# RWKV keys kept unnormalised: the reciprocal squared norm moves into the Gram mask and the eviction of the inverse products

### What does this kernel compute?

```python
kf = heads(k.astype(F32))
kk = kf * p['rw_kk'].reshape(RW_HEADS, RW_HD)
kk = kk * lax.rsqrt(jnp.sum(kk * kk, axis=-1, keepdims=True) + 1e-12)
a_h = heads(a)
kf = kf * (1.0 + (a_h - 1.0) * p['rw_ka'].reshape(RW_HEADS, RW_HD))

def step(S, inp):
    r_t, w_t, k_t, v_t, kk_t, b_t = inp          # b_t = kk_t * a_h
    sa = jnp.einsum('bhij,bhj->bhi', S, kk_t)
    S = (S * w_t[:, :, None, :] - sa[..., None] * b_t[:, :, None, :]
         + v_t[..., None] * k_t[:, :, None, :])
    return S, jnp.einsum('bhij,bhj->bhi', S, r_t)
```

### What was edited?

The norm is no longer applied to the keys. TensorE still sums the squares, but VectorE takes them from PSUM, adds 1e-12 and forms the reciprocal (`key_norms`); the root on ScalarE and `norm_rows` on TensorE are gone. The reciprocal squared norm, one number for each token and head, multiplies the strict mask of the Gram blocks (`norm_masks`, `MN`) and, on VectorE, the inverse products as they leave PSUM (`inverse_out`, which was a plain copy on ScalarE). Key scaling and its product with `ga` (`input_slot(3)`) stand ahead of the first level of the inverse in VectorE's order. `masked` uses two operations in place of one where queries take part. Some buffers that held 512 columns hold the 256 that are used, and `AR` is laid out with its queries behind its keys.

```diff
@@ TensorE
-    def norm_rows(n, pair, u, j, c):
-        pe.wait_ge(*rq_r.now(n))
-        apart(pe, idle_pe)
-        for b in range(NBK):
-            for e in range(2):
-                last = mm(Tb[0][HALF[e], b * P:(b + 1) * P], nr[:, 2 * b + e:2 * b + e + 1].broadcast_to([P, HD]), ident[:], start=True, stop=True)
-        last.then_inc(nb_pe.sem, 1)
...
     def chunk_products(n, pair, u, j, c):
         for h in range(2):
-            pe.wait_ge(*inv_a[h].now(n, 3))
+            pe.wait_ge(*gu_r[h].now(n))
...
-        if nxt:
-            norm_rows(*nxt)
@@ ScalarE
-    def inverse_out(n, pair, u, j, c):
-        for h in range(2):
-            act.wait_ge(*inv_pe[h].now(n))
-            f(GU[:, h].rearrange("p b g d -> p (b g d)"), G[h][:], ACT.Copy).then_inc(inv_a[h].sem, 1)
...
         if nxt:
-            act.wait_ge(*sx_pe.now(nxt[0]))
...
-            f(nr[:], Tb[0][:, 0:2 * NBK], ACT.Sqrt, bias=tiny[:, 0:1]).then_inc(sdx_r.sem, 1)
             exps(*nxt)
@@ VectorE
     def masked(bank, bp, n, pair, u, j, c):
+        v.wait_ge(*mn_r.now(n))
         for e in range(2):
             v.wait_ge(*gr_pe.now(n, 2 * bp + e + 1))
+            by_kind = bank[e][:].rearrange("p (b k c) -> p b k c", b=2, k=4)
             if final(c) and 2 * bp >= BB:
-                tt(GM[:, u, e, 2 * bp:2 * bp + 2].rearrange("p b k c -> p b (k c)"), bank[e][:].rearrange("p (b k) -> p b k", b=2),
-                   masks[:].rearrange("p k c -> p (k c)").unsqueeze(1).broadcast_to([P, 2, 4 * C]), ALU.mult).then_inc(gr_m.sem, 1)
-            else:
-                tt(GM[:, u, e, 2 * bp:2 * bp + 2, 0:4:2], bank[e][:].rearrange("p (b k c) -> p b k c", b=2, k=4)[:, :, 0:4:2],
-                   masks[:, 0:4:2].unsqueeze(1).broadcast_to([P, 2, 2, C]), ALU.mult).then_inc(gr_m.sem, 1)
+                tt(GM[:, u, e, 2 * bp:2 * bp + 2, 1:4:2], by_kind[:, :, 1:4:2], masks[:, 1:4:2].unsqueeze(1).broadcast_to([P, 2, 2, C]), ALU.mult)
+            tt(GM[:, u, e, 2 * bp:2 * bp + 2, 0:4:2], by_kind[:, :, 0:4:2], MN[:, e, 2 * bp:2 * bp + 2], ALU.mult).then_inc(gr_m.sem, 1)
...
         if level == 3:
-            v.wait_ge(*nb_pe.now(n))
-            link(stt(out=kk, in0=xs[:, 1], scalar=par(KK, pair), in1=Tb[0][:], op0=ALU.mult, op1=ALU.mult))
+            link(ts(kk, xs[:, 1], par(KK, pair), None, ALU.mult))
             link(stt(out=rn[:], in0=kk, scalar=-1.0, in1=ga[:], op0=ALU.mult, op1=ALU.mult))
...
-    def input_root(link, n, pair, u, j, c):
-        v.wait_ge(*sdx_r.now(n))
-        link(nc.vector.reciprocal(nr[:], nr[:]))
-        v.sem_inc(rq_r.sem, 1)
+    def key_norms(link, n, pair, u, j, c):
+        v.wait_ge(*sx_pe.now(n))
+        flat = n2[:, n % 3].rearrange("p e b -> p b e")
+        link(ts(flat, Tb[0][:, 0:2 * NBK].rearrange("p (b e) -> p b e", e=2), 1e-12, None, ALU.add))
+        v.sem_inc(sum_r.sem, 1)
+        link(nc.vector.reciprocal(n2[:, n % 3].rearrange("p e b -> p (e b)"), n2[:, n % 3].rearrange("p e b -> p (e b)")))
+
+    def norm_masks(n, pair, u, j, c):
+        if n == 0:
+            v.wait_ge(kinds_set, 1)
+        for e in range(2):
+            last = tt(MN[:, e, :, 0], masks[:, 0:1].broadcast_to([P, NBK, C]), n2[:, n % 3, e].unsqueeze(2).broadcast_to([P, NBK, C]), ALU.mult)
+        last.then_inc(mn_r.sem, 1)
+
+    def inverse_out(n, pair, u, j, c):
+        for h in range(2):
+            v.wait_ge(*inv_pe[h].now(n))
+            tt(GU[:, h].rearrange("p b g d -> p b (g d)"), G[h][:].rearrange("p (b d) -> p b d", b=NBK),
+               n2[:, n % 3, h].unsqueeze(2).broadcast_to([P, NBK, P]), ALU.mult).then_inc(gu_r[h].sem, 1)
@@ VectorE's step
         chunk(7)
+        if nxt:
+            input_slot(3, il, *nxt)
         if ch:
             inverse(FINE, *ch)
         if nxt:
-            input_root(il, *nxt)
+            key_norms(il, *nxt)
         if ch:
             inverse(FINE + 1, *ch)
         if nxt:
-            input_slot(3, il, *nxt)
             input_slot(5, il, *nxt)
         merged_pieces(s, True)
+        if ch:
+            inverse_out(*ch)
+        if nxt:
+            norm_masks(*nxt)
         if ch:
             evict_qi(*ch)
```

More of the change, by code:

```diff
@@ L2304, in rwkv_phase @@
         ec_before = ec[:, :, 0:C].rearrange("p (b c) t -> p b c t", c=2)
-        nr = p.sb("nr", [P, 2 * NBK])
-        AR = p.sb("AR", [P, 2, NBK, 2, P])
+        n2 = p.sb("n2", [P, 3, 2, NBK])
+        MN = p.sb("MN", [P, 2, NBK, 2, C])
+        AR = p.sb("AR", [P, 2, NBK + NBK // 2, P])
         Bn, Kt, vT = (p.sb(n, [P, 2, W]) for n in ("Bn", "Kt", "vT"))
-        bon = p.sb("bon", [P, 2, W])
+        bon = p.sb("bon", [P, 2, OWN])
         wc = p.sb("wc", [P, 3, NCH])
@@ L2321, in rwkv_phase @@
         GU = p.sb("GU", [P, 2, NBK, 2, C])
-        QT = p.sb("QT", [P, W])
+        QT = p.sb("QT", [P, OWN])
         IP = p.sb("IP", [P, NCH, HD])
@@ L2325, in rwkv_phase @@
         SOP = p.sb("SOP", [HD, P])
[L2326 to L2329, removed]
+        oT, gsq, bg, tg = (p.sb(n, [P, OWN]) for n in ("oT", "gsq", "bg", "tg"))
         macc, sgb, ob = merged.macc, merged.sgb, merged.ob
@@ L2346, in rwkv_phase @@
         raw_in, bg_in = [F("raw0", 128), F("raw1", 128)], F("bg_in", 16)
-        NPO, NDI, NDO = 3, 11, 7
+        NPO, NDI, NDO = 3, 12, 7
         dvf, dvt, po = F("dvf", NDI), F("dvt", NDO), F("po", NPO)
@@ L2350, in rwkv_phase @@
         mixed, sq_r, cum_r, rkk_r, kk_r, r1_out, exp_r = F("mix"), F("sqr"), F("cum"), F("rkr"), F("kkr"), F("r1o"), F("exr", 2)
-        sx_pe, sdx_r, rq_r, nb_pe, bon_pe, bon_r = F("sxpe"), F("sdx"), F("rq"), F("nbpe"), F("bope"), F("bnr")
+        sx_pe, sum_r, bon_pe, bon_r = F("sxpe"), F("smr"), F("bope"), F("bnr")
         mean_pe, mean_r, gsq_r, sv_pe, sdv_r, nrm_r = (F(n) for n in ("mnpe", "mnr", "gsq", "svpe", "sdv", "nrm"))
@@ L2356, in rwkv_phase @@
         inv_v = [F("iv0", 3), F("iv1", 3)]
-        inv_a = [F("ia0", 3), F("ia1", 3)]
+        inv_a = [F("ia0", 2), F("ia1", 2)]
+        gu_r = [F("gu0"), F("gu1")]
+        kinds_set, mn_r = p.sem("kinds_set"), F("mkr")
         FINE_OPS = 2 * (SUB - 2) + 2
@@ L2367, in rwkv_phase @@
         so_st = stored_out["prompt_states"]
-        flows = [*raw_in, mixed, lo_pe, bon_r, mean_r, dd_r, bg_in, dvf, dvt, po, t_r, ga_r, pads, sq_r, cum_r, rkk_r, kk_r, r1_out, exp_r, sx_pe, sdx_r, rq_r, nb_pe,
+        flows = [*raw_in, mixed, lo_pe, bon_r, mean_r, dd_r, bg_in, dvf, dvt, po, t_r, ga_r, pads, sq_r, cum_r, rkk_r, kk_r, r1_out, exp_r, sx_pe, sum_r,
                  bon_pe, mean_pe, gsq_r, sv_pe, sdv_r, nrm_r, tm_pe, tm_cp, gr_pe, gr_m, fine, qi_pe, qi_r, wi_pe,
-                 *inv_pe, *inv_v, *inv_a, st_pe, st_r, o_cp, tg_r, gated]
+                 *inv_pe, *inv_v, *inv_a, *gu_r, mn_r, st_pe, st_r, o_cp, tg_r, gated]
         NPREP = 3
@@ L2452, in gate_tile @@
                     sp.wait_ge(*gated.before(n))
-                    sp.dma_start(bg[:, BEFORE:], bsrc[:, 1 + OWN0:1 + T]).then_inc(bg_in.sem, 16)
+                    sp.dma_start(bg[:], bsrc[:, 1 + OWN0:1 + T]).then_inc(bg_in.sem, 16)
                 def branches():
@@ L2559, in _ @@
                 g.tensor_copy(lvl[:], tables.levels[:]).then_inc(lvl_set, 1)
+                g.tensor_copy(MN[:, :, :, 1].rearrange("p e b c -> p (e b) c"), masks[:, 2:3].broadcast_to([P, 2 * NBK, C])).then_inc(kinds_set, 1)
                 def fine_inverse(n, pair, u, j, c):
@@ L2617, in mean_product @@
                     apart(pe, idle_pe)
-                    mm(Y0[:, OWNS], bones[:], oT[:, u, OWNS], start=True, stop=True).then_inc(mean_pe.sem, 1)
+                    mm(Y0[:, OWNS], bones[:], oT[:], start=True, stop=True).then_inc(mean_pe.sem, 1)
                 def lora_products(out, cur, n, pair, u, j, c):
@@ L2680, in sums @@
                         apart(pe, idle_pe)
-                        mm(Tb[1][:, OWNS], bones[:], gsq[:, OWNS], start=True, stop=True).then_inc(sv_pe.sem, 1)
+                        mm(Tb[1][:, OWNS], bones[:], gsq[:], start=True, stop=True).then_inc(sv_pe.sem, 1)
                     if nxt:
@@ L2721, in turn @@
                 def turn(b, n, pair, u, j, c):
-                    for k, src in enumerate((AR[:, u, b, 0], Bn[:, u, b * P:(b + 1) * P], Kt[:, u, b * P:(b + 1) * P], vT[:, u, b * P:(b + 1) * P])):
+                    for k, src in enumerate((AR[:, u, b], Bn[:, u, b * P:(b + 1) * P], Kt[:, u, b * P:(b + 1) * P], vT[:, u, b * P:(b + 1) * P])):
                         last = tr(Tb[b % 2][:, k * P:(k + 1) * P], src, ident[:])
@@ L2736, in grams @@
                                     last = mm(bank[e][HALF[cc], k0:k0 + a * C].rearrange("p (a t) -> p a t", a=a),
-                                              src[HALF[e], u, t0:t0 + C], AR[HALF[e], u, b, 0:a, HALF[cc]], start=True, stop=True)
+                                              src[HALF[e], u, t0:t0 + C], AR[HALF[e], u, b:b + 2 * a - 1:2, HALF[cc]], start=True, stop=True)
                                     if i == 1 and k == 1 and cc == 1:
@@ L2750, in chain @@
```

(44 more changed lines are left out.)

### Where does the old version spend its time?

One profiled execution on the slowest core, in us unless ns is written; L12 is line 12 of the kernel. 1 busy time (PEld: TensorE's weight loads), 2 busy tenths in 40 slices (PEclk: granted clock), 3 DMA queues, 4 the chain that ended last, 5 costly groups with the idle time before them and its releaser, 6 DMA issues. The chain is left out here.

```text
span 1588.7 us, 31363 instructions; the slowest of 8 cores (1567.2 to 1588.7 us)
## 1 busy us (share of the span) xinstructions
PE 1325.4 (83%) x12678; PEld 972.7 (61%) x12678; DVE 767.8 (48%) x1489; ACT 550.6 (35%) x1124; POOL 462.6 (29%) x769
## 2 busy tenths in 40 slices
PE   4899998897899978993899294688898888889869
PEld 3555556895676766642566264467676777777654
DVE  4555554224633527762565444245455556555331
ACT  5345541111100115751454052244444444444110
POOL 2100014958544621200000400035244344253200
PEclk9999999999989989995899596799999999899979
DMA  7101112643223265427131430453442432433430
GB/s 220 47 27 31 31 44 94 187 116 113 88 57 116 83 181 141 150 77 163 45 91 41 135 101 1 109 119 72 111 94 57 109 87 56 98 72 74 133 112 28
DMA packets 226984, 147.44 MB, mean 93 GB/s; under 512 B 135685, under 2 KB 210282, under 8 KB 225431
## 3 DMA queue, kind: packets, MB, share of 16 engines
q1 hardware_dynamic: 223176, 136.44, 31.9%
q0 software_dynamic: 3296, 7.58, 1.7%
q10 hardware_dynamic: 370, 1.42, 0.3%
HBM read 108.70 MB, written 36.70 MB: 92 GB/s over the span
## 5 line engine op out<-in xcount | busy, mean ns | idle before, releaser
L414 PE MATMUL z_acc<-hT,z_wg 128*128 128x424 f32 (+1 forms) x464 | 169.4, 523 | 5.4 <-DVE z_xa L651 5.4
L414 PEld LDWEIGHTS z_acc<-hT,z_wg 128*128 128x128 f32 x464 | 88.5, 193 | 81.2 <-issue 81.1
L3090 DVE TENSOR_SCALAR r_St<-r_SO,r_wc 128x64 f32<-128x64 f32 x128 | 36.2, 283 | 130.2 <-PE r_SO L2753 125.5
L2646 PE MATMUL r_M<-h_own,mw 128*128 128x264 f32 x384 | 98.8, 414 | 0.0
L606 PE MATMUL z_acc<-pw_wz,z_wg 128*128 128x176 f32 (+2 forms) x352 | 79.9, 376 | 9.7 <-POOL z_wg L703 8.5
L2646 PEld LDWEIGHTS r_M<-h_own,mw 128*128 128x128 f32 x384 | 75.9, 203 | 16.6 <-issue 2.2
L1647 PE MATMUL a_S<-a_kh,a_qh 97*128 97x512 f32 (+1 forms) x128 | 70.1, 635 | 17.6 <-DMA a_kh<-kT 17.6
L606 PE MATMUL z_acc<-hT,z_wg 128*128 128x176 f32 (+2 forms) x352 | 79.6, 379 | 2.9 <-DVE z_st L1172 2.9
L2573 POOL TENSOR_TENSOR r_fine_xt<-r_fine_xt,r_fine_p 64x14 f32<-64x14 f32 (+6 forms) x224 | 75.8, 338 | 17.5
L2571 POOL TENSOR_TENSOR r_fine_p<-r_fine_xt,r_fine_g 64x14 f32<-64x14 f32 (+6 forms) x224 | 75.4, 337 | 17.6
L606 PE MATMUL z_acc<-hT,pw_wukv 128*128 128x176 f32 (+2 forms) x352 | 79.7, 380 | 0.0
(11 more groups left out here) (593 smaller groups left out, 3066.7 us busy)
## 6 DMA issues: line engine op xcount, KB each, us to landing
z_wg<-in_w_in SPq DMA_DIRECT2D x22, 1024.0 KB, 6.3
mw<-in_w_in SPq DMA_DIRECT2D x12, 1024.0 KB, 7.5
ra<-zT SPq DMA_DIRECT2D x32, 256.5 KB, 3.8
kT<-p_qkT SPq DMA_DIRECT2D x16, 384.0 KB, 3.7
a_kh<-kT SPq DMA_DIRECT2D x7, 768.0 KB, 6.5
z_wg<-in_w_in SPq DMA_DIRECT2D x9, 512.0 KB, 4.1
v_d<-p_vb SPq DMA_DIRECT2D x16, 256.0 KB, 3.3
a_vh<-v_d SPq DMA_DIRECT2D x8, 512.0 KB, 10.8
```

The costliest lines, as they stand in the source:

```text
L414: last = nc.tensor.matmul(acc[c][:, 0:tn], wt[:, u, k], hT[:, k, t0:t0 + tn], start=(k == 0), stop=(k == KD - 1))
L2646: last = mm(M[:, 0:GTOK], weights[:, k], h[:, k], start=(k == 0), stop=(k == KD - 1))
L3090: ts(St[:, (k + 1) % 2], bank, wc[:, n % 3, k:k + 1], None, ALU.mult).then_inc(st_r.sem, 1)
```

### How fast was the old version?

| | us |
|---|---|
| median of 3 runs | 1628.58 |
| lowest and highest | 1587.94, 1631.80 |
| profiled execution, time | 1590.72 |
| its span on the slowest core | 1588.7 |
| busy: TensorE | 1325.4 (83%) |
| busy: VectorE | 767.8 (48%) |
| busy: ScalarE | 550.6 (35%) |
| busy: GpSimd | 462.6 (29%) |
| RWKV phase, from and to about | 1000 to 1545 |

### What did the forecast say?

TensorE was taken as the limit of the RWKV phase. 1588.7 - 23 (removed products and waits) + 15 (key scaling) + 8 (GU eviction) + 3 (split mask) gave about 1592, forecast as 1591 us, range 1574 to 1631 us.

### What happened to the run time?

The kernel now needs 3.5% more time.

The changed kernel is slower: the ratio of its time to that of the kernel before is 1.0349, with a 95% interval from 1.0256 to 1.0443. Its median was 1665.38 us in 4 runs (1646.96 to 1779.11) against 1614.44 us in 4 runs (1587.94 to 1631.8); the ratio leaves out runs in which the cores of one die ran longer at a lower clock, so it is the number to go by. The profiled executions took 1590.72 and 1653.19 us.

The account below looks back on a forecast made before the run.

Parts of the forecast that it names:

- The removed products: TensorE, RWKV phase: dropping the norms' broadcast products saves 17 us plus 6 us of waits, -23 us.
- Key scaling ahead of the first level of the inverse: VectorE, RWKV phase: key scaling and its product with ga delay TensorE, 1.0 us for 15 steps, +15 us.
- The eviction of GU on VectorE: RWKV phase: GU queues behind slot 5 and the merged piece, so chunk_products start 0.5 us later, +8 us.
- The relief that I had credited: VectorE, RWKV phase: slot 5 ends earlier, leaving chunk_products 0.5 us later despite two operations of about 0.7 us.
- The norm masks and the split mask: RWKV phase: norm masks cost 0 to 3 us; mask split in four final chunks, 0.75 us each, +3 us.
- The row it rested on: RWKV step shown: TensorE already stands still 1.75 us for the inverse's first level; 0.54 and 0.71 us more delay it 1.2 us.

### Why was the prediction wrong?

The prediction was 1591 us, no measurable change; the time moved by 3.5% (interval 2.6% to 4.4%) to the slow side, and 1665 us lies outside its range of 1574 to 1631 us.

The main cause is VectorE's new order and what it does to TensorE's clock. TensorE waits in each step for X (the inverse so far, copied by VectorE), Y (a half product, evicted by ScalarE) and GU (the inverse products, evicted by ScalarE before and by VectorE now). In the RWKV stage, from the first gate product to the first product of the output phase, the change took 39.9 us more (531.5 to 571.4 us, medians over 8 cores). The stage is TensorE's busy and idle time, and three terms divide the difference. TensorE stood still 31.4 us more (84.7 to 116.1 us). Its products became slower: its busy time was 455.3 us at a mean granted clock of 0.895, where the same products took 430.4 us at 0.944 once the key scaling was put back behind the inverse and GU was evicted by ScalarE; that is 24.9 us. The removed products gave 16.4 us back (446.8 to 430.4 us). 31.4 + 24.9 - 16.4 = 39.9.

That the order is the cause, and that the missing products alone are not, is shown from both sides. With key scaling behind the inverse and GU on ScalarE (by a constant factor, the norm left out), the stage took 522.8 us, 8.7 us less than before the change, without the broadcast products. With eight products of their shape put back and the order left as changed, it took 590.0 us at a clock of 0.893 (584.9 us and 0.907 on the four cores that never stood at 0.81). The missing products may still share in the size of the loss: two operations put on VectorE ahead of X in the kernel before, which has these products, lengthened the wait for X on core 0 from 17.0 to 30.6 us and made TensorE's products slower by 8.6 us; in the kernel without them, the same lengthening (17.6 to 31.7 us) made them slower by 23.2 us. What in the two kernels makes that difference stays open.

Step by step:

- "The removed products are worth 1.1 us a step, 17 us, and 6 us of waits." Right for the products, 16.4 us of busy time. The waits were counted on one side only: the 6.9 us ahead of the products went, but the wait for Y, which they had covered, rose from 1.2 to 7.4 us, so that of the 6 us under 1 us was left.
- "Key scaling ahead of the first level of the inverse delays TensorE by 1.0 us in 15 steps, +15 us." Nearly right as a wait: on core 0 the wait for X on VectorE rose from 17.0 to 30.5 us, and all idle time ahead of the same products from 20.3 to 40.3 us.
- "The eviction of GU on VectorE makes its readers start 0.5 us later a step, +8 us." Mis-sized by nearly half: the time TensorE stood ahead of the readers of GU rose from 6.6 to 21.2 us, +14.6 us. Two evictions of 0.69 us follow the next step's preparation (`input_slot(5)`) and the merged piece in VectorE's order; in one step they ran from 1262.57 to 1263.85 us, and the readers started at 1263.95 us, after TensorE had stood still for 0.94 us. The relief that I had credited was real, though: with key scaling put back behind the inverse the wait on VectorE for GU was 34.5 us and not 19.7.
- "The norm masks and the split mask cost 3 to 6 us." No wait of that size appears where the masked blocks are waited for, ahead of the LoRA products: 9.3 us before and 9.6 us after, on core 0.
- The step that failed outright is one that the sum did not have: it added waits at a fixed clock, and put the slowing of TensorE's other products at nothing, without a reason. It forecast 17 us less busy time in this stage, and it rose by 8.5 us (446.8 to 455.3 us). The row it rested on, 1.75 us of standing still at X in one step (that is the gap of the weight loads; that of the products was 1.64 us), had a clock of 1.00 around it. In the changed kernel, in one step on core 0, TensorE stood at this place for 2.86 us, the clock fell from 1.00 (2.4 GHz) to 0.50 (1.2 GHz) before the gap ended, and it stayed at 0.50 for some 6 us in which TensorE was working again. Filling these gaps with 62.5 us of unused products brought the clock in the stage to 0.948 (0.895 in the change), and all other products became 27 us faster on core 0 (453.6 to 426.6 us); the stage grew by only 1.5 us.

The Trainium skill, "TensorE: Matmul & The Clock Gate", Part 1 (The HAM clock gate), says that the throttled state is the default and that activity releases it. The traces agree: the granted clock was 1.00 ahead of the gap of 2.86 us, 0.50 at its end, and 1.00 again from 1291 us on, with TensorE at work since 1284.07 us.

The two placements do not add up. Against the kernel with neither (and GU times a constant on ScalarE), 522.8 us, early key scaling alone gave +35.1 us (557.9), GU on VectorE alone +39.7 us (562.5), both +48.6 us (571.4). Each lengthens the gap that follows it, and the early key scaling shortens the wait for GU by 14.8 us; the clock falls once, with either (0.897 and 0.907), and hardly further with both (0.895).

The rest of the measured loss is not from this stage. In the profiled execution core 7, the slowest, took 76.0 us more than core 7 before (1651.4 against 1575.4 us): 38.0 us of it lie in the RWKV stage and 29.5 us in the first phase, whose code did not change. Cores 6 and 7 had a granted clock of 0.81 there for some 150 us, the six others 1.00. Cores 0 to 5 of that execution ended at 1609.4 to 1630.7 us, against 1567.2 to 1588.7 us before. None of six further kernels with parts of the change showed this in its first phase, but three of them showed 0.81 on pairs of cores later in their profiles, and in a run of the kernel before, cores 0 and 1 had a mean clock of 0.914 and the six others 0.925 to 0.928. So nothing ties it to the change, though that was not settled. What is shown to be the change's is 2.5% (39.9 of 1590 us); the interval of the ratio begins at 2.6%.

### What carries over to other kernels?

A wait of TensorE in a steady loop can have two prices: its length, and the slower products behind it if the clock falls. Before work is moved ahead of an operation for which TensorE already stands still, or from a waiting engine to a busy one, read the granted clock in short windows around that wait, and count an added microsecond there as more than one: here 31.4 us of added standing still came with 24.9 us of slower products. And when two moves share an engine's order, undo both together as well as each: here either alone gave back 9 or 14 us of the stage, both 49 us.

### What did the runs show of the hardware that was not expected?

- In the profiled stage, 62.5 us of unused products in the gaps at X cost 1.5 us: the granted clock rose from 0.895 to 0.948.
- The clock fell while TensorE stood still, within one wait of 2.86 us: 0.91 in the half microsecond from 1283.0 us, 0.50 in the next, with the last product ended at 1281.2 us.
- Beside 1.00 and 0.50 a third level appeared, 0.81, in four of eight profiled executions, each time on a pair of neighbouring cores or two such pairs: cores 6 and 7 of the changed kernel for 155 us of dense products in the first phase (90 to 245 us), cores 0 and 1 for 55 us of the RWKV stage with the key scaling put back, cores 2 and 3 and cores 6 and 7 with the products put back, cores 4 and 5 with the gap filled. The Trainium skill, "TensorE: Matmul & The Clock Gate", Part 1, tells of a peak-current limiter that sets 13/16 (0.8125) for the whole die when three of its cores run dense products. The level agrees; in the first phase of the changed kernel only two of the four cores of the die showed it while the other two, with the same products, had 1.00, and the measurement decides.
- A VectorE eviction of 128x512 from PSUM times a broadcast operand took 0.69 us (L3177), ScalarE's plain copy 0.60 us: moving it cost little as work and much as order.
